# Summing the modulation into one row ahead of head 0, and broadcasting it from DRAM by ACT's queue ahead of W_o

**Profiler page.** The page is one execution under the profiler, slowest core; times in us unless marked ns, Lnnn a source line. Parts: engine busy times, 40 slices in busy tenths (PEclk is TensorE's granted clock), DMA queues, the critical chain, the costliest instruction groups (busy, mean ns, idle before and its releaser), DMA issues.

```text
span 1135.8 us, 15430 instructions
## 1 busy us (share of the span) xinstructions
PE 1037.4 (91%) x4558; PEld 712.5 (63%) x4559; DVE 738.4 (65%) x1001; ACT 434.8 (38%) x693; POOL 334.7 (29%) x305
## 2 busy tenths in 40 slices
PE   0999799999999999999899983799999999999976
PEld 0755576666666666665478872577777777777632
DVE  8279554555454555555478888777777777777636
ACT  0342434344333344433521102445555545555402
POOL 1000213242222323222324432233333333333226
PEclk9999899999999999999899995799999999999999
DMA  9977001111111211115222236589989785699565
GB/s 345 333 270 240 7 1 19 28 17 21 21 21 17 33 21 17 26 17 169 55 66 75 75 130 242 216 325 342 351 342 353 295 319 199 247 341 359 176 239 219
DMA packets 100453, 187.12 MB, mean 165 GB/s; under 512 B 70210, under 2 KB 70210, under 8 KB 85058
## 3 DMA queue, kind: packets, MB, share of 16 engines
q1 hardware_dynamic: 88724, 165.71, 42.3%
q0 software_dynamic: 10656, 16.80, 4.3%
q10 hardware_dynamic: 1040, 4.19, 1.1%
HBM read 181.21 MB, written 27.33 MB: 184 GB/s over the span
## 4 chain that ended last, share of the span: by engine, by line
PE 81%; DVE 9%; DMA 4%; issue 3%; ACT 2%; POOL 1%; SPq 0%; DVEq 0%; ACTq 0%; POOLq 0%
PE banks L610 75%; PE banks L921 3%; DVE kT_lo L1357 1%; DMA reg_work<-reg_work 1%; DVE reg_mod L1276 1%; PE banks L620 1%; DMA reg_up<-in_w_mod_dram 1%; PE banks L938 1%; DMA reg_x<-y_rows 1%; PE banks L868 1%; DMA reg_mod<-in_b_mod_dram 1%; DVE reg_h L1378 0%; PE banks L652 0%; DVE reg_up L1360 0%; DMA reg_work<-h_rows,idx_u 0%
## 5 line engine op out<-in xcount | busy, mean ns | idle before, releaser
L1664 DVE TENSOR_TENSOR wgu_lo<-gu_ring,wgu_hi 128x2048 fp32r<-128x2048 f32 x72 | 164.5, 2286 | 90.7 <-ACT wgu_hi L1217 89.4
L1217 ACT ACTIVATE wgu_hi<-gu_ring 128x2048 fp32r x70 | 134.0, 1915 | 131.7 <-PE banks L610 128.0
L1080 ACT ACTIVATE reg_work<-banks 128x512 f32<-128x512 f32 x192 | 93.4, 489 | 231.4 <-PE banks L610 231.0
L610 PE MATMUL banks<-reg_work 128*65 128x512 f32 (+3 forms) x384 | 155.8, 488 | 0.0
L1367 DVE TENSOR_REDUCE nm<-banks 128x1 fp32r<-128x128 f32 (+7 forms) x128 | 96.1, 756 | 80.8 <-PE banks L610 79.2
L610 PE MATMUL banks<-reg_x,reg_work 128*128 x288 | 129.6, 593 | 1.7 <-DVE reg_work L1675 1.7
L610 PE MATMUL banks<-qT_hi,kT_hi 97*128 97x512 f32 x192 | 121.4, 632 | 6.2 <-DMA qT_hi<-nm 4.7
L610 PE MATMUL banks<-wgu_hi,xgT_hi 128*128 128x512 f32 x288 | 116.9, 406 | 2.8 <-DVE xgT_lo L1654 2.8
L610 PE MATMUL banks<-wgu_hi,xgT_lo 128*128 128x512 f32 x288 | 113.7, 395 | 0.0
L610 PE MATMUL banks<-wgu_lo,xgT_hi 128*128 128x512 f32 x288 | 112.9, 392 | 0.0
L610 PEld LDWEIGHTS banks<-reg_x,reg_work 128*128 128x128 f32 x288 | 52.0, 190 | 53.6 <-issue 53.6
(11 more groups left out here) (303 smaller groups left out, 2053.7 us busy)
## 6 DMA issues: line engine op xcount, KB each, us to landing
gu_ring<-in_w_gate_dram SPq DMA_DIRECT2D x32, 1024.0 KB, 6.3
gu_ring<-in_w_up_dram SPq DMA_DIRECT2D x32, 1024.0 KB, 9.3
reg_x<-in_w_down_dram SPq DMA_DIRECT2D x32, 1024.0 KB, 8.0
reg_up<-in_w_mod_dram SPq DMA_DIRECT2D x16, 1024.0 KB, 6.6
reg_x<-in_x_dram SPq DMA_DIRECT2D x2, 2048.0 KB, 14.5
reg_klo<-in_w_mod_dram SPq DMA_DIRECT2D x4, 1024.0 KB, 5.9
reg_work<-in_w_mod_dram SPq DMA_DIRECT2D x4, 1024.0 KB, 5.3
reg_work<-inv_rows SPq DMA_DIRECT2D x32, 128.0 KB, 3.8
```

Of the source, the lines that this page charges most:

```text
L610: return nc.tensor.matmul(o, a, b, start=start, stop=stop, skip_group_check=True)
L1080: nc.scalar.activation(probs[c % 4][:, 0:w], PS[:, s_bank(c), 0:w], ACT.Exp).then_inc(exp_done, 1)
L1217: nc.scalar.activation(wgu_hi[half][:], raw[:, :, half * 4:half * 4 + 4, :], ACT.Copy).then_inc(gu_hi, 1)
L1664: dve_.tensor_tensor(wgu_lo[half][:], raw[:, :, half * 4:half * 4 + 4, :], wgu_hi[half][:].bitcast(F32), ALU.subtract).then_inc(gu_lo, 1)
```

**Old kernel.**

| what | value |
|---|---|
| median of 3 runs | 1136.7 us (1135.9 to 1138.12) |
| profiled execution's own time | 1137.55 us |
| its span | 1135.8 us |
| TensorE busy | 1037.4 us, 91% |
| VectorE busy | 738.4 us, 65% |
| ACT busy | 434.8 us, 38% |
| mean DMA rate over the span | 165 GB/s |
| W_o's issue on ACT's queue | at 526.72 |
| oT_lo of the first token tile (VectorE) | at 569.00, for 1.21 us |
| first matmul of the output projection | at 570.36 |

**Task.**

```python
mod = (silu(c) @ w_mod + b_mod)          # 1 x 6144
sh1, sc1, g1, sh2, sc2, g2 = split(mod, 6)
h = x * (1 + sc1) + sh1
y = mla(h)                               # z = h @ w_in, rms norms, rope, 16 heads, @ w_o
x = layer_norm(ALPHA * x + (1 + g1) * y, ln_g[0], ln_b[0])
h = x * (1 + sc2) + sh2
y = hier_moe(h)
x = layer_norm(ALPHA * x + (1 + g2) * y, ln_g[1], ln_b[1])
```

**Modification.** The eight sums are made ahead of head 0 with a 128 x 1 column of ones, so that each gives one row of 512 in partition 0. ACT copies each row from PSUM back into `acc`. SyncE stores the row of 4096 into DRAM. In head 14, at chunk 3, ACT issues five broadcast loads (ln_g, ln_b, sc2, sh2, g1), ahead of W_o at chunk 6, and at head 15's chunk 0 one of g2. VectorE builds A2, B2 and g1p in place in head 15 with operations on whole rows. ln_g and ln_b were loaded by SyncE before. Some semaphores are merged. The diff, without the renamed semaphores and the second layer norm's waits:

```diff
@@ -61,6 +61,7 @@
     inv_freq = (1.0 / np.float32(10000.0) ** (np.arange(0, ROPE, 2, dtype=np.float32) / np.float32(ROPE))).astype(np.float32)
     h2_rows = nc.dram_tensor("h2_rows", [S, D], F32, kind="Internal").ap()
     y_rows = nc.dram_tensor("y_rows", [TOPK * S, D], F32, kind="Internal").ap()
+    mod_rows = nc.dram_tensor("mod_rows", [1, 4 * D], F32, kind="Internal").ap()
     inv_rows = nc.dram_tensor("inv_rows", [2, 512], F32, kind="Internal").ap()
 
     ctx = ExitStack()
...
@@ -479,12 +478,14 @@
 
             sp.wait_ge(xT_done, 16)
             for k in range(2):
-                sp.dma_start(wv_raw[:, k, :].rearrange("p (h n) -> p h n", h=H), ukv[:, k, :, NOPE:]).then_inc(ld_wv, 16)
+                sp.dma_start(wv_raw[:, k, :].rearrange("p (h n) -> p h n", h=H), ukv[:, k, :, NOPE:]).then_inc(ld_win_wv, 16)
             load_wq(0)
             sp.wait_ge(mod_done, MOD_STEPS)
             load_wk(0)
             sp.wait_ge(wq_rest, 1)
             load_wq(QH)
+            sp.wait_ge(rows_taken, 8)
+            sp.dma_start(mod_rows, acc[0:1, 2 * D:]).then_inc(rows_stored, 16)
 
             def spread(h, half):
 
...
@@ -525,9 +526,6 @@
                 for q in range(2):
                     head(hh * 2 + (1 + q), False, q == 1, True, True, hh + q)
             head(H - 3, False, False, True, False, 6)
-            sp.wait_ge(qp_done, 2 * H)
-            sp.dma_start(Ga, ln_g[0, 0:1, :].broadcast_to([P, D])).then_inc(ld_ln, 16)
-            sp.dma_start(Ba, ln_b[0, 0:1, :].broadcast_to([P, D])).then_inc(ld_ln, 16)
             head(H - 2, False, True, False, False, 7)
             head(H - 1, False, False, False, False, 7, False)
 
...
@@ -762,13 +760,11 @@
 
             def mod_row(m):
 
-                sec, half = (2, 4, 3, 5)[m // 2], m % 2
                 if m == 0:
                     pe.wait_ge(mod_done, MOD_STEPS)
-                    pe.wait_ge(max_done, H * T)
                 elif m >= 2:
-                    pe.wait_ge(bc_out, m - 1)
-                mm(PS[:, m % 2, :], ones[:], acc[:, sec * D + half * 512:sec * D + half * 512 + 512], True, True).then_inc(bc_done, 1)
+                    pe.wait_ge(rows_taken, m - 1)
+                mm(PS[0:1, m % 2, :], ones[:, 0:1], acc[:, 2 * D + m * 512:2 * D + m * 512 + 512], True, True).then_inc(rows_summed, 1)
 
             def head(h, hp, first, nxt, pair):
 
...
@@ -791,8 +787,6 @@
                         rough(n, np_, 1, pair)
                     if nxt and c >= 6:
                         rough(n, np_, c - 4, pair)
-                    if not nxt and 4 <= c < 8:
-                        mod_row(c - 4)
                     if c >= 2:
                         values(h, hp, c - 2)
                     elif not first:
...
@@ -803,18 +797,23 @@
             for half in range(2):
                 for t in range(4):
                     ins = nc.tensor.transpose(PS[0:2 * ROPE, 2 + half, t * P:(t + 1) * P], turn_tab[:, half * 4 + t, :], ident[:])
-            ins.then_inc(tab_turned, 1)
+            ins.then_inc(turned_rope, 1)
+            for m in range(4):
+                mod_row(m)
             zn_tile(T - 1)
+            for m in range(4, 8):
+                mod_row(m)
             pe.wait_ge(wq_rest, 1)
             pe.wait_ge(znT_out, T)
             pe.wait_ge(zlo_out, T)
             q_proj(0, 0, 4)
             q_proj(0, 1, 5)
             pe.wait_ge(krot_done, 1)
+            pe.wait_ge(rows_taken, 8)
             for half in range(2):
                 for t in range(4):
                     ins = nc.tensor.transpose(PS[0:2 * ROPE, half, t * P:(t + 1) * P], k_rot[:, half * 4 + t, :], ident[:])
-            ins.then_inc(krT_done, 1)
+            ins.then_inc(turned_rope, 1)
             pe.wait_ge(wk_rest, 1)
             k_proj(0, 6)
             k_proj(1, 7)
...
@@ -838,9 +837,6 @@
             head(H - 1, 1, False, False, None)
             values(H - 1, 1, CHUNKS - 2)
             values(H - 1, 1, CHUNKS - 1)
-            for m in range(4, 8):
-                mod_row(m)
-
 
             pe.wait_ge(wo_rest, KD)
 
...
@@ -1022,6 +1018,10 @@
                 act.wait_ge(ld_wk, p * 32 + 32)
                 nc.scalar.activation(wk_hi[:], wk_raw, ACT.Copy).then_inc(wk_split, 1)
 
+            def row_taken(m):
+                act.wait_ge(rows_summed, m + 1)
+                nc.scalar.activation(acc[0:1, 2 * D + m * 512:2 * D + m * 512 + 512], PS[0:1, m % 2, :], ACT.Copy).then_inc(rows_taken, 1)
+
             for t in range(T):
 
                 if t == T - 1:
...
@@ -1035,6 +1035,9 @@
                 act.wait_ge(ms_done, 2 * t + 2)
                 nc.scalar.activation(rms[:, t, :], ms[:, t, :], ACT.Sqrt, bias=eps_rms[:]).then_inc(rms_done, 1)
 
+                if t == T - 1:
+                    for m in range(4):
+                        row_taken(m)
                 act.wait_ge(znT_done, t + 1)
                 for j in range(5):
                     src = PS[:, 4 + 2 * (t % 2), j * P:(j + 1) * P] if j < 3 else PS[:, 5 + 2 * (t % 2), (j - 3) * P:(j - 2) * P]
...
@@ -1096,6 +1099,12 @@
                             if not first:
                                 act.wait_ge(pv_done, h * CHUNKS)
                             v_head(n, np_)
+                        if c == 3 and isinstance(h, int) and h == H - 2:
+                            act.wait_ge(qp_done, 2 * H)
+                            act.wait_ge(rows_stored, 16)
+                            for dst, src in ((Ga, ln_g[0, 0:1, :]), (Ba, ln_b[0, 0:1, :]), (A2, mod_rows[:, 2 * D:3 * D]),
+                                             (B2, mod_rows[:, D:2 * D]), (g1p, mod_rows[:, 0:D])):
+                                act.dma_start(dst, src.broadcast_to([P, D])).then_inc(ld_ln, 16)
                         if c == 6 and isinstance(h, int) and h == H - 2:
                             act.wait_ge(vh_out, H)
                             act.dma_start(wo_sb, w_o[0].rearrange("(k p) n -> p k n", p=P)).then_inc(ld_wo, 16)
...
@@ -1106,6 +1115,8 @@
                         if c == 8 and np_ == 1 and wk_left:
                             split_wk(pair_next)
                     else:
+                        if c == 0:
+                            act.dma_start(g2p, mod_rows[:, 3 * D:4 * D].broadcast_to([P, D])).then_inc(rows_stored, 16)
                         if c == 3:
                             act.wait_ge(ld_wo, 16)
                             act.wait_ge(lo_out, 2 * H)
...
@@ -1117,15 +1128,17 @@
                     if c == 6:
                         o_copy(h, 0)
 
+            for m in range(4, 8):
+                row_taken(m)
             act.wait_ge(z_done, T)
-            act.wait_ge(ld_wv, 32)
+            act.wait_ge(ld_win_wv, 48)
             nc.scalar.activation(wv_hi[:], wv_raw, ACT.Copy).then_inc(wv_split, 1)
-            act.wait_ge(tab_turned, 1)
+            act.wait_ge(turned_rope, 1)
             for half in range(2):
                 cols = slice(half * 512, (half + 1) * 512)
                 ins = nc.scalar.activation(q_turn[NOPE:P, cols], PS[0:2 * ROPE, 2 + half, :], ACT.Copy, scale=SCALE)
             ins.then_inc(tab_out, 1)
-            act.wait_ge(krT_done, 1)
+            act.wait_ge(turned_rope, 2)
             for half in range(2):
                 cols = slice(half * 512, (half + 1) * 512)
                 nc.scalar.activation(kT_hi[0][NOPE:QH, cols], PS[0:ROPE, half, :], ACT.Copy)
...
@@ -1378,24 +1391,19 @@
                 dve_.tensor_tensor(out, o_un[0:VH, half, :].rearrange("p (t q) -> p t q", t=4),
                                    inv_bc[0:VH, half, :].rearrange("p (t q) -> p t q", t=4), ALU.mult).then_inc(on_out, 1)
 
-            def mod_row(m):
-
-                half = slice((m % 2) * 512, (m % 2) * 512 + 512)
-                src = PS[:, m % 2, :]
-                dve.wait_ge(bc_done, m + 1)
-                if m < 2:
-                    ins = dve_.tensor_scalar(g1p[:, half], src, 1.0, None, ALU.add)
-                elif m < 4:
-                    if m == 2:
-                        dve.wait_ge(ld_ln, 32)
-                    dve_.scalar_tensor_tensor(out=A2[:, half], in0=src, scalar=1.0, in1=Ga[:, half], op0=ALU.add, op1=ALU.mult)
-                    ins = dve_.scalar_tensor_tensor(out=B2[:, half], in0=src, scalar=1.0, in1=Ba[:, half], op0=ALU.add, op1=ALU.mult)
-                elif m < 6:
-                    dve.wait_ge(bc_out, m - 1)
-                    ins = dve_.tensor_tensor(B2[:, half], src, B2[:, half], ALU.add)
-                else:
-                    ins = dve_.tensor_scalar(g2p[:, half], src, 1.0, None, ALU.add)
-                ins.then_inc(bc_out, 1)
+            def modulation(c):
+
+                if c == 4:
+                    dve.wait_ge(ld_ln, 80)
+                    dve.wait_ge(pv_done, (H - 1) * CHUNKS)
+                    dve_.scalar_tensor_tensor(out=r_buf[0], in0=A2, scalar=1.0, in1=Ba, op0=ALU.add, op1=ALU.mult)
```

(44 more changed lines are left out.)

**Effect.** Run time went up by 0.89%.

The changed kernel takes 1147.64 us (1146.52 to 1147.93, 4 runs) against 1137.41 us of the kernel before beside it (1135.9 to 1138.62, 4 runs): ratio 1.0089, 95% interval 1.0071 to 1.0106, 10.2 us slower. The time lies 0.14 us above the predicted range, and the forecast was +2.5 us.

The account below looks back on a forecast made before the run. The prediction took TensorE to bound the kernel, with short waits setting the pace where the change acts. Its terms, 3 - 1.5 + 1 = +2.5 us on 1136.7, gave 1139.2 us, range 1134.0 to 1147.5.

Parts of the forecast that it names:

- +3 around W_o: Head 14 into head 15: five 512 KB broadcasts ahead of W_o on ACT's queue end it 2 to 4 us later.
- -1.5 in head 15: Head 15: with four broadcasting matmuls gone, ACT's exponentials and splits bind and end perhaps 1.5 us sooner.
- +1 ahead of head 0: Ahead of head 0: ACT taking eight row sums costs +1 to +2 us, less the q projection's clock gain; net +1.
- head 14's stall: Head 14: ACT is held by five broadcast issues, but the stall there takes that up; no added time.
- slow tail: Head 14 into 15: head 13's inverted-sums store caught behind broadcasts; SyncE's series starts after W_o, 5 to 8 us later.
- the clock as a possibility: Ahead of head 0: q projection gains if the clock stays up; also part of the faster case, 1133 us.
- The last four broadcasting sums: End of head 15: removing these four matmuls gives little, since the projection cannot start before VectorE's oT_lo.

**Why the prediction was wrong.**

The forecast was 1139.2 us, +2.5, as the sum of +3 around W_o, -1.5 in head 15 and +1 ahead of head 0. Measured: 1147.64 us, +10.2. The traces put -1.5 us ahead of head 0, +4.1 between there and head 15's first scores, +0.6 from those to its chunk 4, +5.3 from there to the output projection and +1.4 in the first output tile.

**Main cause: VectorE's new operations in head 15 stood ahead of the inverse of that head's first softmax sums, and they and GpSimd's shut each other out.** The prediction said that with TensorE freed ACT's exponentials and splits would bind in head 15, which would then end 1.5 us sooner. This step failed. It priced the matmuls that leave TensorE and gave no time to what takes their place on VectorE: six operations on whole rows in SBUF, the on-chip memory that VectorE and GpSimd both read, instead of half rows read from PSUM. The shortening itself came, and larger than forecast: from the scores of head 15's chunk 4 to its last exponential 11.4 us passed instead of 14.0. Nothing of it reached the projection, which waited for VectorE. In the changed kernel GpSimd's four wo_lo rows took 13.98 us together, where each took some 2.4 us before, and the four VectorE operations beside them took 2.83 to 3.41 us, where with GpSimd idle the three with two inputs take 1.2 us and the tensor_scalar 0.69. The inverse came at 569.88 instead of 559.93, and the projection 5.3 us later on top of head 15's own lateness. TensorE had then idled for 13.06 us, and the first output tile took 1.4 us more at a granted clock that had fallen from 1.00 to 0.50 (1.2 GHz).

With these operations moved behind oT_lo the kernel went from a ratio of 1.0089 to 1.0040, 5.6 us. With them left there and all eight wo_lo rows on VectorE it went to 1.0049, although VectorE had four operations more. So it is not VectorE's amount of work; each engine waited for the other's operation to end.

In the kernel before this showed only once, on VectorE's last wo_lo row (2.54 us from 564.51, beside a GpSimd row that ended at 565.96), and the prediction did not take it up. The operations that the change replaces read PSUM and were not held up: beside a GpSimd operation that ran from 555.28 to 557.65 they took 0.69 and 0.68 us. With the modulation moved away the stretch from chunk 4 to the projection took 18.0 us instead of 19.7, close to the 1.5 us less that was forecast; but there too VectorE and not ACT ended it, with a wo_lo row and a normalisation that took 2.07 and 2.83 us beside GpSimd.

The Trainium skill, "SBUF — State Buffer", section "Who interferes with whom", states this as an exclusive lock: VectorE with two inputs in SBUF, or in its two-port mode, and a GpSimd operation that reads SBUF block each other for the whole instruction, and issue order decides who waits. The traces agree. With the operations moved away, a VectorE row issued at 558.78 into a GpSimd operation that ended at 559.78 took 2.08 us and ended 1.08 us after it, close to the 1.2 us that it takes alone. And two VectorE operations issued at 553.57 and 554.70, the first just ahead of GpSimd's at 553.59, took 1.21 us each, while that row of GpSimd's took 4.58 us.

**Around W_o: the wait was right and its size near, one step was wrong.** The prediction had five broadcasts ahead of W_o put W_o and the small transfer behind it 3 us later, and held that head 14's stall would take up ACT's five issues. The transfer ended 2.7 us later (546.58 against 543.84). But the attention was 1.5 us ahead by then, so that this stretch cost 4.1 us: the early gain was lost in a wait whose end W_o sets. The step that failed here is that the stall would take up the issues: they stood in the chain themselves, 523.05 to 526.68, and W_o was issued at 528.41 instead of 526.72, though ACT had reached them early. So 1.7 us of the 2.7 came with a later issue, which the prediction had at nothing, and 1.0 us with a longer transfer; that the sum came near 3 is in part luck. With the modulation late and all broadcasts issued on SyncE's queue behind head 15's transfers, W_o was issued at 525.07, head 15 began 3.4 us sooner than with the late modulation alone, and the kernel came to a ratio of 1.0006, 3.9 us below that one. What the bytes ahead of W_o and what the issues cost each was not measured apart. That the store of head 13's inverted sums would be caught, which the prediction had as its slow tail, came half true: SyncE could issue the broadcast behind it only 6.33 us after the store (531.64 against 525.31; before 2.09 us), but the series still got out ahead of W_o's end.

**Ahead of head 0: the wrong sign.** The prediction put +1 us on eight sums that ACT must take one by one. They filled the gaps in which TensorE's clock had fallen to 0.50; it stayed at 1.00, and the attention ran 1.5 us early. The kernel before with nothing but the sums and copies added took 1134.73 us, ratio 0.9980 (0.9971 to 0.9990), so the sums cost nothing and gave time. The prediction had named the clock as a possibility, inside a term whose sign it got wrong.

**The last four broadcasting sums.** The prediction said they give little, since the projection has to wait for oT_lo, the last operand that VectorE makes, in any case (before: it ended at 570.21, the projection's first matmul came at 570.36). That held: in all four kernels without them the projection started some 0.15 us behind oT_lo. But they had kept TensorE at work until the projection. With them gone and the modulation behind oT_lo, TensorE idled for 6.07 us, the first matmuls took 0.63 us instead of 0.39, and the first output tile 12.9 us instead of 11.2. This cost the prediction did not have.

**What to carry to other kernels.**

When work leaves the bottleneck, price what replaces it on the engine that takes it over, operation by operation, and ask what stands behind it in that engine's queue: here a reciprocal of 0.18 us that opens a series of transfers. An operation that reads PSUM can be held up, and hold up GpSimd, when it reads SBUF instead and GpSimd works beside it. A gain ahead of a wait that a large transfer ends is lost in that wait, unless the transfer is issued sooner as well.

**What the runs showed of the hardware.**

- More matmuls can take less time: eight row sums in two idle gaps kept the granted clock at 1.00 (2.4 GHz) instead of 0.56 and 0.50 (1.2 GHz), and the kernel with them alone was 2.3 us faster by its ratio (0.9980).
- A transfer of 2 KB on SyncE's queue took 8.1 to 12.4 us over the six kernels while ACT's queue loaded W_o (11.79 us before at 366 and 376 GB/s in all, 11.62 us changed at 348 to 383), and ended when W_o had landed or up to 0.6 us later; behind 3 MB of broadcasts on its own queue one took 9.95 us, and others of the same kind took 2 to 3 us.
- Two engines that exclude each other can be slower than one: four wo_lo rows each on VectorE and GpSimd, with the modulation between them, went on until 572.90; with all eight on VectorE and the same modulation the last ended at 568.26. Of these 4.6 us 0.8 lie ahead of that work, which began at 552.79 instead of 553.57.
